# Turning rows of silu(gate) times up in 32x32 blocks with a DMA in place of TensorE transposes

**Profile.** One profiled execution on the slowest core, in us unless ns is written; L12 is line 12 of the kernel. 1 busy time (PEld: TensorE's weight loads), 2 busy tenths in 40 slices (PEclk: granted clock), 3 DMA queues, 4 the chain that ended last, 5 costly groups with the idle time before them and its releaser, 6 DMA issues.

```text
span 580.6 us, 8517 instructions; the slowest of 8 cores (576.7 to 580.6 us)
## 1 busy us (share of the span) xinstructions
PE 569.1 (98%) x3336; PEld 472.3 (81%) x3336; DVE 331.1 (57%) x637; ACT 262.4 (45%) x419; POOL 18.5 (3%) x30
## 2 busy tenths in 40 slices
PE   7999999999999999999999999999999999999996
PEld 5788888888888878888888978787888888888884
DVE  3896443544653465344579538778765445466424
ACT  3877433433342334232475442476555444455322
POOL 0010000000000000000000002110000000000000
PEclk9999999999999999999999999999999999999999
DMA  7963334434233423332989514595664455554101
GB/s 197 334 240 110 109 114 131 158 106 125 100 127 91 139 82 124 91 110 75 322 291 283 158 54 165 203 313 190 246 217 160 149 191 218 217 217 151 68 0 73
DMA packets 39384, 93.60 MB, mean 161 GB/s; under 512 B 9008, under 2 KB 22576, under 8 KB 33456
## 3 DMA queue, kind: packets, MB, share of 16 engines
q1 hardware_dynamic: 36944, 92.87, 48.1%
q10 hardware_dynamic: 2400, 0.18, 0.4%
HBM read 82.53 MB, written 10.50 MB: 160 GB/s over the span
## 4 chain that ended last, share of the span: by engine, by line
PE 95%; DMA 2%; DVE 1%; issue 1%; ACT 0%; SPq 0%; DVEq 0%; POOLq 0%; POOL 0%
PE ps L496 79%; PE ps L531 7%; DMA xT<-in_xT 2%; PE ps L574 2%; PE ps L503 1%; PE ps L712 1%; PE ps L552 1%; PE ps L669 1%; PE ps L823 1%; PE ps L729 1%; PE ps L697 0%; PE ps L706 0%; PE ps L720 0%; SPq L353 0%; PE ps L556 0%
## 5 line engine op out<-in xcount | busy, mean ns | idle before, releaser
L496 PE MATMUL ps<-ring,hT 128*128 128x512 f32 x672 | 159.8, 393 | 0.0
L496 PEld LDWEIGHTS ps<-ring,hT 128*128 128x128 f32 x672 | 124.0, 188 | 27.3 <-issue 2.1
L496 PE MATMUL ps<-ring,h2T 128*128 128x512 f32 x528 | 124.7, 392 | 0.3 <-DVE h2T L1565 0.3
L496 PEld LDWEIGHTS ps<-ring,h2T 128*128 128x128 f32 x528 | 98.2, 188 | 20.5 <-DVE h2T L1565 0.5
L496 PE MATMUL ps<-ring,hT_own 128*128 128x512 f32 x288 | 70.5, 397 | 4.0 <-DVE ring L1307 2.6
L867 ACT ACTIVATE ring<-raw,firsts 128x512 fp32r<-128x512 f32 x104 | 66.9, 713 | 2.2 <-DMA raw<-in_q_tiles 2.1
L496 PEld LDWEIGHTS ps<-ring,hT_own 128*128 128x128 f32 x288 | 52.9, 188 | 16.2 <-issue 3.7
L1234 DVE SCALAR_TENSOR_TENSOR ring<-raw,firsts,ring 128x512 fp32r<-128x512 f32 x96 | 65.6, 746 | 0.9 <-ACT ring L867 0.7
L496 PE MATMUL ps<-down_w,aT 128*128 128x512 f32 x264 | 62.0, 390 | 0.0
L496 PEld LDWEIGHTS ps<-down_w,aT 128*128 128x128 f32 x264 | 49.4, 188 | 10.6 <-DVE aT L1601 0.5
L1178 ACT ACTIVATE silu<-ps,rstd 128x256 f32<-128x256 f32 x22 | 10.4, 473 | 85.3 <-PE ps L496 82.4
(11 more groups left out here) (188 smaller groups left out, 587.2 us busy)
## 6 DMA issues: line engine op xcount, KB each, us to landing
raw<-in_ffn_halves SPq DMA_DIRECT2D x20, 1024.0 KB, 5.6
down_raw<-in_down SPq DMA_DIRECT2D x11, 1024.0 KB, 8.1
xin<-in_x SPq DMA_DIRECT2D x16, 512.0 KB, 3.6
xT<-in_xT SPq DMA_DIRECT2D x14, 512.0 KB, 3.6
k_cols<-k_out SPq DMA_DIRECT2D x64, 64.0 KB, 1.8
raw<-in_out_halves SPq DMA_DIRECT2D x4, 1024.0 KB, 5.0
v_rows<-v_out SPq DMA_DIRECT2D x40, 64.0 KB, 1.8
v_far<-v_rows SPq DMA_DIRECT2D x8, 320.0 KB, 6.4
```

Source lines behind the costliest of these rows:

```text
L496: last = nc.tensor.matmul(dst, stationary(s, k), moving(m, k), start=start and k == ks[0] and n == 0, stop=stop and k == ks[-1] and n == 2)
```

**Timings so far.**

| what | us |
|---|---|
| runs before, lowest, median, highest | 580.48, 581.27, 581.70 |
| the profiled execution's own time | 582.46 |
| its span on the slowest core (core 4) | 580.6 |
| spans of the eight cores | 576.7 to 580.6 |
| granted TensorE clock, all cores | 0.997 to 1.0 of full speed |

**Reference program.**

```python
x = x + rms_norm(mix, g_post_mix[l])
h = rms_norm(x, g_pre_ffn[l])
f = (jax.nn.silu(h @ w_gate[l]) * (h @ w_up[l])) @ w_down[l]     # 1024 -> 2816 -> 1024
x = x + rms_norm(f, g_post_ffn[l])
```

**Patch.** In units 0 to 9, VectorE turns `arow` in 32x32 blocks (`block_a`) into `a_block`; a DMA issued by ScalarE stores that to an internal DRAM tensor, and four more, also issued by ScalarE, load it back with the blocks in their places (`raw_aT`). The high and low part are then made from `raw_aT` in place of PSUM bank 7. TensorE's transposes stay in unit 10 alone. Down products run two units behind their gate and up products, and splits and loads of the down panels come one unit later; the last down panel is split in two halves.

```diff
@@ sync: order of loads @@
             for j in range(2, UNITS):
                 load_raw(2 * (P_FFN + j))
                 load_raw(2 * (P_FFN + j) + 1)
-                if j == 2:
-                    load_down(0)
-                load_down(j - 1)
+                load_down(j - 2)
+            load_down(UNITS - 2)
             load_down(UNITS - 1)
@@ tensor @@
+    halves_of = lambda j: [slice(0, DM)] if j < UNITS - 1 else [slice(0, DM // 2), slice(DM // 2, DM)]
             def turn_a(j):
                 pe.wait_ge(S["act_done"], GU_AT[j, 1] + 1)
-                if j >= 1:
-                    pe.wait_ge(S["a_lo"], j)
...
             for j in range(1, UNITS):
                 gate_up(j, 0)
-                turn_a(j - 1)
                 gate_up(j, 1)
-                if j + 1 < UNITS:
-                    down(j - 1)
-            down(UNITS - 2, [(0, 0), (0, 1)])
+                if j >= 2:
+                    down(j - 2)
             turn_a(UNITS - 1)
-            down(UNITS - 2, [(1, 0)])
+            down(UNITS - 2, [(0, 0), (0, 1), (1, 0)])
             down(UNITS - 1, [(0, 0), (0, 1)])
             down(UNITS - 2, [(1, 1)])
             down(UNITS - 1, [(1, 0), (1, 1)])
@@ scalar @@
             def a_high(j):
-                act.wait_ge(S["a_rows"], j + 1)
                 if j >= 2:
                     act.wait_ge(S["down_done"], 2 * (j - 1))
-                copy(aT[:, j % 2, 0], ps[:, 7].rearrange("p (f n) -> p f n", f=2)).then_inc(S["a_hi"], 1)
+                if j == UNITS - 1:
+                    act.wait_ge(S["a_rows"], 1)
+                    src = ps[:, 7]
+                else:
+                    act.wait_ge(S["a_loaded"], 16 * QUADS * (j + 1))
+                    src = turned_a(j)
+                copy(flat_aT(j, 0), src).then_inc(S["a_hi"], 1)
+
+            def store_a(j):
+                act.wait_ge(S["a_blocked"], 2 * j + 2)
+                act.dma_start(a_blocks[j], a_block[:, j % 2]).then_inc(S["a_stored"], 16)
+
+            def load_a(j):
+                if j >= 2:
+                    act.wait_ge(S["a_lo"], j - 1)
+                act.wait_ge(S["a_stored"], 16 * (j + 1))
+                blocks = a_blocks[j].rearrange("(q c) (b x) -> b c q x", q=QUADS, b=QUADS)
+                for b in range(QUADS):
+                    act.dma_start(raw_aT[b * QUAD:(b + 1) * QUAD, j % 2].rearrange("p q f a c -> p q (f a c)"), blocks[b]).then_inc(S["a_loaded"], 16)

             gated(0, 0)
             gated(0, 1)
             split(2 * (P_FFN + 2))
-            split_down(0)
+            store_a(0)
             for j in range(1, UNITS):
                 if 1 < j < UNITS - 1:
                     split(2 * (P_FFN + j + 1))
+                if j >= 2:
+                    store_a(j - 1)
                 gated(j, 0)
-                a_high(j - 1)
+                if j >= 2:
+                    a_high(j - 2)
                 if j + 1 < UNITS:
                     split(2 * (P_FFN + j + 1) + 1)
-                split_down(j)
+                load_a(j - 1)
+                split_down(j - 1)
                 gated(j, 1)
+            a_high(UNITS - 2)
+            split_down(UNITS - 1)
             a_high(UNITS - 1)
@@ vector @@
+            def block_a(j, a):
+                dve.wait_ge(S["act_done"], GU_AT[j, a] + 1)
+                if j >= 2:
+                    dve.wait_ge(S["a_stored"], 16 * (j - 1))
+                V.transpose(a_block[:, j % 2, :, :, a], arow[:, j % 2, a].rearrange("p (f b c) -> p b f c", b=QUADS, c=QUAD)).then_inc(S["a_blocked"], 1)
...
                 gated(j, 0)
-                a_low(j - 1)
+                if j + 1 < UNITS:
+                    block_a(j, 0)
+                if j >= 2:
+                    a_low(j - 2)
                 if j + 1 < UNITS:
                     split(2 * (P_FFN + j + 1) + 1)
-                split_down(j)
+                split_down(j - 1)
                 gated(j, 1)
+                if j + 1 < UNITS:
+                    block_a(j, 1)
+            a_low(UNITS - 2)
+            split_down(UNITS - 1)
             a_low(UNITS - 1)
```

More of the change, by code:

```diff
@@ L81, in build_program @@
     p_blocks = nc.dram_tensor("p_blocks", [OWN_CHUNKS * HEADS // 2, P, 2 * DENSE], F32, kind="Internal").ap()
+    a_blocks = nc.dram_tensor("a_blocks", [UNITS - 1, P, OWN_CHUNKS * FW], F32, kind="Internal").ap()
     far_rows = nc.dram_tensor("far_rows", [HEADS, OWN_Q, DIL, HD], F32, kind="Internal").ap()
@@ L166, in build_program @@
     down_w = sb("down_w", [P, 2, 2, 2, DM], F32R, after("ring1"))
-    x1, h2, gain_mix, gain_post, row_sq, h2T, down_raw, silu, arow, aT = row(
+    x1, h2, gain_mix, gain_post, row_sq, h2T, down_raw, silu, arow, aT, a_block, raw_aT = row(
         after("mixrow"), ("x1", [OWN_CHUNKS, DM], F32), ("h2", [OWN_CHUNKS, DM], F32), ("gain_mix", [DM], F32),
         ("gain_post", [DM], F32), ("row_sq", [DM], F32), ("h2T", [2, KT, OWN], F32R), ("down_raw", [2, 2, DM], F32),
-        ("silu", [2, FW], F32), ("arow", [2, OWN_CHUNKS, FW], F32), ("aT", [2, 2, 2, OWN], F32R))
+        ("silu", [2, FW], F32), ("arow", [2, OWN_CHUNKS, FW], F32), ("aT", [2, 2, 2, OWN], F32R),
+        ("a_block", [2, QUADS, FW // P, OWN_CHUNKS, QUAD], F32), ("raw_aT", [2, QUADS, FW // P, OWN_CHUNKS, QUAD], F32))
+    flat_aT = lambda j, part: aT[:, j % 2, part].rearrange("p f n -> p (f n)")
+    turned_a = lambda j: raw_aT[:, j % 2].rearrange("p q f a c -> p (f a) q c")
     ps = nc.alloc_psum_tensor("ps", [P, 8, 512], F32)
@@ L189, in build_program @@
         late_consts mix_turned mT_hi mT_lo y_done y_sq y_mean y_root x1_done x1_sq x1_mean x1_root h2_turned h2_hi h2_lo
-        d_hi d_lo gu_done silu_done act_done a_rows a_hi a_lo down_done o_sq o_gained o_mean o_root out_done stored""".split()
+        d_hi d_lo gu_done silu_done act_done a_blocked a_stored a_loaded a_rows a_hi a_lo down_done o_sq o_gained o_mean o_root out_done stored""".split()
     S = {n: nc.alloc_semaphore(n) for n in sem_names}
@@ L831, in down @@
                 for a, half in parts:
+                    if j == UNITS - 1 and half:
+                        pe.wait_ge(S["d_lo"], UNITS + 1)
                     last = products(ps[:, 2 * a + half, :], lambda s, f: aT[:, j % 2, s, f, a * P:(a + 1) * P],
@@ L1151, in split_down @@
                     act.wait_ge(S["down_done"], 2 * (j - 1))
-                copy(down_w[:, j % 2, 0], down_raw[:, j % 2]).then_inc(S["d_hi"], 1)
+                for n in halves_of(j):
+                    copy(down_w[:, j % 2, 0, :, n], down_raw[:, j % 2, :, n]).then_inc(S["d_hi"], 1)
             for a in range(OWN_CHUNKS):
@@ L1567, in split_down @@
             def split_down(j):
-                dve.wait_ge(S["d_hi"], j + 1)
-                V.tensor_tensor(down_w[:, j % 2, 1], down_raw[:, j % 2], down_w[:, j % 2, 0].bitcast(F32), ALU.subtract).then_inc(S["d_lo"], 1)
+                for at, n in enumerate(halves_of(j)):
+                    dve.wait_ge(S["d_hi"], j + at + 1)
+                    V.tensor_tensor(down_w[:, j % 2, 1, :, n], down_raw[:, j % 2, :, n], down_w[:, j % 2, 0, :, n].bitcast(F32), ALU.subtract).then_inc(S["d_lo"], 1)
             dve.wait_ge(S["late_consts"], 32)
@@ L1594, in gated @@
                 dve.wait_ge(S["silu_done"], o + 1)
-                if j >= 2:
-                    dve.wait_ge(S["a_rows"], j - 1)
                 V.scalar_tensor_tensor(arow[:, j % 2, a], ps[:, GU_BANK(j, a), FW:], rstd[:, 2 + a:3 + a], silu[:, o % 2], ALU.mult, ALU.mult).then_inc(S["act_done"], 1)
@@ L1600, in a_low @@
                 dve.wait_ge(S["a_hi"], j + 1)
-                V.tensor_tensor(aT[:, j % 2, 1], ps[:, 7].rearrange("p (f n) -> p f n", f=2), aT[:, j % 2, 0].bitcast(F32), ALU.subtract).then_inc(S["a_lo"], 1)
+                V.tensor_tensor(flat_aT(j, 1), ps[:, 7] if j == UNITS - 1 else turned_a(j), flat_aT(j, 0).bitcast(F32), ALU.subtract).then_inc(S["a_lo"], 1)
+            def block_a(j, a):
[3 more added lines that the diff above has]
+                V.transpose(a_block[:, j % 2, :, :, a], arow[:, j % 2, a].rearrange("p (f b c) -> p b f c", b=QUADS, c=QUAD)).then_inc(S["a_blocked"], 1)
             gated(0, 0)
             gated(0, 1)
+            block_a(0, 0)
+            block_a(0, 1)
             split(2 * (P_FFN + 2))
-            split_down(0)
             for j in range(1, UNITS):
```

**Outcome.** The edit saved 0.96% of the run time.

The changed kernel takes 575.9 us (median of 5 runs) against 581.7 us for the kernel before in the same comparison: a ratio of 0.9904 with a 95% interval of 0.9885 to 0.9923. The forecast was 576.5 us. Two of the five runs of the changed kernel took 627.0 and 649.0 us with the cores of one die at a granted TensorE clock of 0.84 to 0.91 of full speed, and the ratio compares the undisturbed runs alone, of which the changed kernel's three took 575.48, 575.62 and 575.90 us.

What follows compares the result with a forecast made beforehand. TensorE was taken to bound the feed-forward stage; 581.27 us less 4.9 us for the transposes of ten units, with nothing net at the stage's end, gave 576.4 us. Likeliest 576.5 us, range 575.3 to 578.8 us.

Steps and rivals of the forecast that it cites:

- The size: Feed-forward stage, TensorE's stream: four transposes cost 0.49 us per unit; taking them out of ten units saves 4.9 us.
- Room on the other engines: Feed-forward units of 16.3 us: added VectorE transposes (0.45 us each) and ScalarE DMA issues (0.33 us each) fit without waits.
- The end of the stage: Stage's end: last down split plus a_low, 4.4 us, against TensorE's 4.4 us; wait 0 to 0.4 us, nothing net.
- The rival: ScalarE's DMA issues cost about 2 us each, ScalarE needs 19.1 us per unit, kernel near 599 us; slower chance 0.04.

**Why the prediction was right, and where its steps were off.**

The main cause is settled: the change takes 40 transposes out of the stream of TensorE, the engine that sets the pace, and each group of four held that stream for 0.49 us. With four idle transposes put back per unit the changed kernel took 580.92 us, as long as the kernel before (581.07 us beside it); with the transposes merely left out of the kernel before it took 575.97 us, as short as the changed one (575.9 us).

*The size.* The prediction put the four transposes at 0.49 us per unit, 4.9 us over ten units. The unit, 16.81 us before, came out at 16.32 us, and leaving the transposes out of the kernel before, with nothing in their place, made the feed-forward stage (first weight load of a gate/up product to start of the last down product) 4.8 us shorter (186.6 to 181.8 us). The step held. It held because the cost was read from the spacing of weight loads in a stretch without waits, not from the matmul's busy time, which is 98% of the span in either kernel.

*Room on the other engines.* This held in its conclusion and missed in two sizes. An issue of a DMA on ScalarE's queue was put at 0.33 us; the store's was 0.34 us, but the loads' had a median of 0.45 and a maximum of 1.75 us. And the store was expected to land in 2.0 us, as the like store in an earlier stage did; it took 3.1 to 10.1 us on the slowest core, 7.0 in the middle. So the expectation of no wait for store and loads was wrong for ScalarE: in one unit it stood still for 4.43 us between the end of a split and the next copy. The timeline of ScalarE there (start us, us, engine, line, operation, count, idle time before it; ACTq is its DMA queue):

```profile
413.61 0.34 ACTq L1200 DMA_DIRECT2D a_blocks<-a_block  x1
...
416.46 2.55 ACT L873 ACTIVATE ring<-raw,firsts 128x512 fp32r<-128x512 f32 x4
420.77 2.62 ACTq L1208 DMA_DIRECT2D raw_aT<-a_blocks  x4
423.44 1.92 ACT L872 ACTIVATE down_w<-down_raw 128x2048 fp32r<-128x2048 f32 x1 [4.43 <-issue]
```

The store is issued at 413.61 us and took 7.1 us to land, so the loads start at 420.77 us: ScalarE, done with its split at 419.01 us, waited 1.8 us for the store and 2.6 us for the four issues. The five waits of this kind came to 7.3 us. They cost nothing, because ScalarE still waited 65.0 us in all for TensorE at the silu of this stage, and the down panel that it was late for is read by TensorE only in the next unit. Without store and loads the kernel took 576.0 us, no less than with them. The rule that bears on the landing time, from the Trainium skill ("Trainium Kernel Development and Optimization", Key Constraints), is that transfers issued from different engines share the same 16 DMA engines and interleave. The trace agrees that they share them: from 405 to 425 us, around the wait above, the queue of the weight loads took 79.4% of the time of the 16 engines and that of store and block loads 8.2%. Whether the weight loads land later for it is not shown: the gate/up loads took 6.3 to 7.3 us by core with the round trip and 5.7 to 6.9 us without it, the down loads 7.5 to 10.4 and 7.0 to 9.8 us.

*The end of the stage.* The prediction set the last split of the down weights and the low part of the last rows, about 4.4 us, against TensorE's four transposes and 18 products before it needs them, also 4.4 us, and expected nothing net from this place, where TensorE had waited 0.45 us. Both sums were loose. The terms named for the first come to 3.9 us and not 4.4, and the 0.35 us for the four transposes stands in no row, where 0.56 us passed from their first weight load to that of the next product (556.58 to 557.14 us). In the changed kernel ScalarE starts the split at 557.07 us, 0.49 us behind the first transpose; the low part is ready 4.04 us later, at 561.11 us, and TensorE comes to it near 561.2 us. So the wait is gone with about 0.1 us to spare. Both sides took 0.1 to 0.2 us longer than forecast, and that they did so together is luck. With TensorE's transposes kept, and only the order of the down work and the halves of the last panel changed, the stage was 0.2 us shorter (186.6 to 186.4 us), which is what this part is worth. Why no more of the 0.45 us came back is not shown.

*The rest.* 4.8 and 0.2 us make the 5.0 us of the stage, yet the medians differ by 5.8 us. The interval of the ratio, 4.5 to 6.7 us, holds both. In the profiled executions the remainder lies ahead of the stage, where both kernels run the same instructions: the slowest core of the kernel before came to the stage at 388.1 us, that of the changed one at 386.4 us, while the means of the eight cores (385.9 and 385.8 us) agree. That speaks for spread from run to run rather than an effect of the change, as does the kernel before run again beside the experiments, with a median of 581.07 us, 5.2 us over the changed one. That the forecast of 576.5 us came within 0.6 us of the median is therefore partly chance; what it had right to 0.1 us is the stage.

*The rival.* The slower outcome needed ScalarE's issues to take about 2 us each, so that ScalarE would set the pace. The longest of the loads' issues took 1.75 us and the median 0.45 us, and with 65.0 us of waiting for TensorE left at the silu ScalarE did not set the pace.

**What to carry to other kernels.**

Where TensorE sets the pace, as here, a small thing in its stream can cost its spacing in full (four transposes, 0.49 us of a unit of 16.81 us): read that cost from the distance between weight loads with and without it. Work may then go to a way that is far slower in itself (here two block transposes, a store and four loads, with several microseconds of latency) when the consumer is moved back far enough (here by a whole unit; whether less would have done no run shows) and the engines that do it have idle time. The Trainium skill ("VectorE: DVE Perf Modes", Rules for kernel authors) advises TensorE for a 128x128 transpose if a destination in PSUM is fine. On this kernel, where TensorE had no time to spare, the measurement decides the other way: 575.9 us against 580.66 us with TensorE turning the rows in the same order of work.

**What the runs showed of the hardware.**

A transfer's time to landing is not set by its shape alone: a store of 256 KB from VectorE's 32x32 blocks landed in 2.0 us in the middle in the earlier stage (issued by SyncE) and in 7.0 us, up to 10.1, here (issued by ScalarE), beside 1 MB loads of weights. Within this stage, on one queue and with one shape, it went roughly with what the weight loads took of the 16 DMA engines' time in the 3 us after the issue: 3.1 us to land at 9.0%, 4.9 us at 27.3%, 6.8 us at 53.2%, and 6.5 to 10.1 us in the seven cases above 90% (slowest core of the changed kernel). No run changed that share by itself. Four 128x128 float32 transposes cost TensorE nearly the same whether they turned fresh rows or an identity that was ready long before: over ten units 4.8 us of the stage went when the first were left out, and 4.7 us came back with the second (181.6 to 186.3 us). So almost none of that cost was waiting for data.
